# Index scores of a hybrid decoder layer: the last 16 prompt queries packed over 128 partitions, and the samples' index rounds with two key buffers

### Which function is being tuned?

```python
def indexer_scores(qi, wi, ki):
    s = jax.nn.relu(jnp.einsum('bqhd,bsd->bqhs', qi, ki))
    return jnp.einsum('bqhs,bqh->bqs', s, wi).astype(jnp.float32)
...
            scores = indexer_scores(qib, wib, ki)
            scores = jnp.where(kpos[None, None, :] <= qp[None, :, None], scores, -jnp.inf)
            vals, idx = lax.top_k(scores, k_top)
            return sparse_attend(qb, k[bidx, idx], v[bidx, idx], jnp.isfinite(vals))
...
        ki_past = cache_kidx_l[page_table].reshape(Bn, PAST_LEN, IDX_DIM).astype(ki.dtype)
        ki_all = jnp.concatenate([ki_past, ki], axis=1)
        scores = indexer_scores(qi, wi, ki_all)
```

### Which lines change?

- Index stage: the 16 last queries are scored before the blocks. Their 1,040 keys are cut in four runs of 260; each run has 32 partitions, so that one relu and one weighted sum per head handle 128 partitions of 260. The product is one plain fp32 matmul per head and run, in place of three split ones. Their mask is made on GpSimd, copied in by VectorE in the middle of the blocks; the copies that build the diagonal sample queries move there too. The repacking by DMA falls away.
- Sample index stage: two buffers for turned keys, and TensorE turns round r+1 before it scores round r. Weighted sums are done for two pairs of rounds at a time (after round 4 and at the end). The scores of the new keys come first, with buffers of their own. Eight relu buffers take the place of four; one buffer fewer holds gathered keys (24 for 25).
- The sample index stage and the gate stage share one block, with no barrier between them.
- Gate stage: the mask of the 16 queries is stored by 16 DMAs of 16 rows in place of 8 of 32. Its other lines change in their indentation only.

```diff
 # index_stage, TensorE
+                pe.wait_ge(roped, 3)
+                for h in range(NIH):
+                    j, odd = divmod(h, 2)
+                    half = slice(64 * odd, 64 * odd + 64)
+                    for c in range(PACK):
+                        last = pe.matmul(core.flat(short_bank(h), SHORTW)[NS * c:NS * c + NS, :],
+                                         core.qit[half, j, 1024:1024 + NS],
+                                         core.kit[half, SHORTW * c:SHORTW * (c + 1)], start=True, stop=True)
+                    last.then_inc(scored, 1)
+
                 pe.wait_ge(lo, 3)
-                pe.wait_ge(acc_free_d, 3)
...
-                    after(pe, relued, 2 * pair - 2 if qb < NT - 1 else 2 * pair)
+                    pe.wait_ge(relued, 2 * pair + 1 if pair < 2 else 2 * pair + 2)
...
 # index_stage, VectorE
+                for h in range(NIH):
+                    weigh(hd.short[:], relu[h % 2][:, 0:SHORTW], core.wshort[:, h:h + 1], h, h)
                 m = 0
                 for qb in blocks:
...
+                    if qb == QB0 + 1:
+                        dve.wait_ge(masked, 1)
+                        dve.tensor_copy(hd.short[96:128, own_keys], core.own_short[96:128, :])
+                        dve.wait_ge(own, 3)
+                        dve.wait_ge(swapped, 16 * 8)
...
 # index_stage, GpSimd
+                pool.wait_ge(summed, NIH)
+                pool.affine_select(out=core.own_short[:], in_=hd.short[:, own_keys], compare_op=ALU.is_ge, fill=NEG,
+                                   base=NS - 128, pattern=[[-1, QROWS[NT - 1]]], channel_multiplier=1).then_inc(masked, 1)
...
 # sample_index_stage, TensorE
+        def score(rnd):
+            after(pe, relued, rnd - 1)
+            if rnd == 1:
+                pe.wait_ge(new_relued, 1)
+            pe.wait_ge(copied_a, rnd + 1)
+            pe.wait_ge(copied_d, rnd + 1)
             for b4 in range(4):
+                last = pe.matmul(core.flat(4 + rnd % 2, 512)[32 * b4:32 * b4 + 32, :],
+                                 core.qibd[:, 4 * (rnd % 2) + b4, :], kt[rnd % 2][:, b4, :], start=True, stop=True)
+            last.then_inc(scored, 1)
...
+        def weigh(two):
+
+            pe.wait_ge(relued, 4 * two + 4)
+            if two == 1:
+                pe.wait_ge(own, 1)
+            for half in range(HALVES):
+                for sg in range(2):
+                    for q in (2 * two, 2 * two + 1):
+                        last = pe.matmul(core.flat(6 + half, 512)[32 * q:32 * q + 32, :], core.wsel[:, sg, half, :],
+                                         relu[2 * q + sg][:], start=(sg == 0), stop=(sg == 1))
+                last.then_inc(summed, 1)
...
+        turn(0)
+        score_new()
+        for rnd in range(rounds):
+            if rnd + 1 < rounds:
+                turn(rnd + 1)
+            score(rnd)
+            if rnd == 0:
+                weigh_new()
+            if rnd == LATE_WEIGHTS:
+                weigh(0)
+        weigh(1)
...
 # sample_index_stage, VectorE
+        for rnd in range(2, rounds):
+            copy(rnd)
+        place(0)
+        place(1)
+        dve.wait_ge(placed, HALVES * NGA // 2)
...
+def samples_to_gates(nc, core, hd, ahead):
+    with nc.Block() as block:
+        sample_index_stage(nc, core, hd, ahead, block)
+        gate_stage(nc, core, hd, ahead.w, block)
```

More of the change, by code:

```diff
@@ L65 @@
 _o = 0
-for _i in range(QB0, NT):
+for _i in range(QB0, NT - 1):
     SOFF[_i] = _o
@@ L917, in _, with weigh @@
                     dve.tensor_scalar(core.wsel[:, sg, :, :], owner[:, sg, :, :], core.wrow[:, sg:sg + 1], None, ALU.mult)
+                dve.memset(core.qibd[:].rearrange("p b n -> p (b n)"), 0.0).then_inc(own, 1)
+                dve.wait_ge(wi_copied, 1)
+                def weigh(s, rows, wi, h, done):
+                    dve.wait_ge(relued, done + 1)
+                    if h == 0:
+                        dve.tensor_scalar(s, rows, wi, None, ALU.mult).then_inc(summed, 1)
+                    else:
+                        dve.wait_ge(summed, done)
+                        dve.scalar_tensor_tensor(s, rows, wi, s, ALU.mult, ALU.add).then_inc(summed, 1)
+                for h in range(NIH):
+                    weigh(hd.short[:], relu[h % 2][:, 0:SHORTW], core.wshort[:, h:h + 1], h, h)
                 m = 0
@@ L963, in _, with sample_index_stage @@
                                        pattern=[[-1, k - 128 * qb]], channel_multiplier=1).then_inc(masked, 1)
-def sample_index_stage(nc, core, hd, ahead):
+def sample_index_stage(nc, core, hd, ahead, block):
     r = At(nc, hd.behind_scores, Map.END)
     keys = core.index_keys
-    relu = [r(f"sample_relu{s}", [128, 512]) for s in range(4)]
-    r0 = At(nc, Map.R0 + 3 * 4320, Map.R0 + 5 * 4320)
-    kt = r0("kidx_turned", [128, 4, 512])
+    rounds = keys.ROUNDS
+    relu = [r(f"sample_relu{s}", [128, 512]) for s in range(rounds)]
+    kt = [nc.alloc_sbuf_tensor_at(f"kidx_turned{x}", [128, 4, 512], F32, offset=Map.R0 + at) for x, at in enumerate((3 * 4320, 4320))]
+    r0 = At(nc, Map.R0 + 3 * 4320 + 8192, Map.R0 + 5 * 4320)
@@ new lines, in sample_index_stage, with _ @@
+    HALVES, LATE_WEIGHTS = 2, 4
+    sem = Sems(nc, None, "sx")
+    turned, copied_a, copied_d = sem("turned"), sem("copied_a"), sem("copied_d")
+    scored, relued, summed, placed, own = sem("scored"), sem("relued"), sem("summed"), sem("placed"), sem("own")
+    new_scored, new_relued, new_summed = sem("new_scored"), sem("new_relued"), sem("new_summed")
+    @block.gpsimd
+    def _(pool):
+        for n in range(keys.AHEAD, 4 * rounds):
+            old = keys.of(n)[1]
+            if old >= 0:
+                pool.wait_ge(turned, 2 * (old // 4) + old % 4 // 2 + 1)
+            keys.gather(pool, n)
+        for x in range(3):
+            ahead.lo(pool, x)
+        for x in range(rounds):
+            pool.wait_ge(keys.gathered[x], 16 * 4)
+        pool.wait_ge(summed, HALVES * NGA // 2)
@@ new lines, in _, with copy @@
+    @block.scalar
+    def _(act):
+        def copy(rnd):
+            act.wait_ge(turned, 2 * rnd + 1)
+            after(act, scored, rnd - 1)
+            act.activation(kt[rnd % 2][:, 0:2, :].rearrange("p b n -> p (b n)"), core.flat(0, 1024), ACT.Copy)\
+                .then_inc(copied_a, 1)
+        copy(0)
+        act.wait_ge(new_scored, 1)
+        act.activation(relu_new[:], core.flat(5, 2 * NS), ACT.Relu).then_inc(new_relued, 1)
+        for rnd in range(rounds):
+            if rnd + 1 < rounds:
+                copy(rnd + 1)
+            act.wait_ge(scored, rnd + 1)
+            act.activation(relu[rnd][:], core.flat(4 + rnd % 2, 512), ACT.Relu).then_inc(relued, 1)
+            ahead.hi(act, rnd - 3 if rnd >= 3 else 3)
@@ new lines, in _, with copy, place @@
+    @block.vector
+    def _(dve):
+        def copy(rnd):
+            dve.wait_ge(turned, 2 * rnd + 2)
+            after(dve, scored, rnd - 1)
+            dve.tensor_copy(kt[rnd % 2][:, 2:4, :].rearrange("p b n -> p (b n)"), core.flat(2, 1024)).then_inc(copied_d, 1)
+        def place(two):
+            rows = slice(64 * two, 64 * two + 64)
+            dst = hd.ss[rows, 0:SQ].rearrange("t (p j a) -> t a j p", j=pairs, a=HALVES)
+            sums = core.flat(6, 1024)[rows, :].rearrange("t (a j p) -> t a j p", a=HALVES, j=pairs)
+            for half in range(HALVES):
+                dve.wait_ge(summed, HALVES * two + half + 1)
+                dve.tensor_copy(dst[:, half], sums[:, half]).then_inc(placed, 1)
+        dve.memset(hd.ss[0:96, SQ:SSW], NEG)
+        copy(0)
+        copy(1)
+        dve.wait_ge(new_summed, 1)
+        dve.tensor_tensor(new[96:128, :], core.c["newkeep"][96:128, :], core.flat(6, NS)[96:128, :], ALU.mult)\
+            .then_inc(own, 1)
+        dve.wait_ge(own, 1)
+        dve.tensor_tensor(hd.ss[96:128, SQ:SSW], new[96:128, :], core.c["newfill"][96:128, :], ALU.add)
+        for rnd in range(2, rounds):
[3 more added lines that the diff above has]
+        dve.wait_ge(placed, HALVES * NGA // 2)
@@ new lines, in _ @@
+        @block.sync
+        def _(sp):
+            for n in range(3, A):
+                col = first[n % 3] + 128 * (n // 3)
+                w.fetch(sp, n, n % 3, [((0, 1024, 128), by_rows(win, slice(col, col + 128)))])
+            with sp.Fori(0, pairs) as i:
+                for part in range(6):
+                    j, n = 2 * i + part // 3, A + 6 * i + part
+                    col = 128 * j + (GBC, 0, GAC)[part % 3]
+                    if part % 3 == 1:
+                        col = (i + 1) * 256 + 128 * (part // 3) - 256
+                        w.fetch(sp, n, 1, [((0, CB * 128, 128), by_rows(wpb, bass.ds(col, 128)))])
+                    else:
+                        w.fetch(sp, n, part % 3, [((0, 1024, 128), by_rows(win, bass.ds(col, 128)))])
+            for m in range(2 + G):
+                n = B + m
+                if m < 2:
```

(270 more changed lines are left out.)

629 lines of the change are left out of this document (143 added, 486 removed).

### What did one profiled run look like?

The page is one execution under the profiler, slowest core; times in us unless marked ns, Lnnn a source line. Parts: engine busy times, 40 slices in busy tenths (PEclk is TensorE's granted clock), DMA queues, the critical chain, the costliest instruction groups (busy, mean ns, idle before and its releaser), DMA issues.

```text
span 1839.0 us, 30836 instructions
## 1 busy us (share of the span) xinstructions
PE 1716.4 (93%) x12025; PEld 1618.7 (88%) x12025; DVE 1262.2 (69%) x2309; ACT 683.4 (37%) x1215; POOL 341.5 (19%) x231
## 2 busy tenths in 40 slices
PE   5869999999999879988779999999999999999997
PEld 5734999999999857776579998999999999999997
DVE  5364767888888959867445378777777776664564
ACT  4243111121211146665542344333333333564453
POOL 1434143222222441122326300000000000000000
PEclk7969999999999879999889999999999999999999
DMA  7232221222222032343637312222222212876553
GB/s 265 67 90 79 57 58 30 70 81 76 82 82 59 15 104 66 120 139 137 216 109 262 102 52 81 82 83 82 71 72 83 93 59 99 265 231 204 161 179 114
DMA packets 162310, 201.28 MB, mean 109 GB/s; under 512 B 20105, under 2 KB 123497, under 8 KB 161761
## 3 DMA queue, kind: packets, MB, share of 16 engines
q1 hardware_dynamic: 143316, 125.91, 22.5%
q0 software_dynamic: 13888, 54.02, 8.7%
q10 hardware_dynamic: 4978, 19.59, 2.8%
HBM read 163.27 MB, written 35.61 MB: 108 GB/s over the span
## 4 chain that ended last, share of the span: by engine, by line
PE 55%; ACT 3%; DVE 2%; issue 2%; DMA 1%; POOL 0%; DVEq 0%; SPq 0%; ACTq 0%
PE ps L2319 24%; PE ps L2727 13%; PE ps L229 8%; PE ps L1910 3%; PE ps L1954 2%; PE ps L1892 2%; PE ps L1876 1%; PE ps L1965 1%; PE ps L1991 1%; DMA down_raw<-in_ffn_down 1%; ACT probs L2098 1%; PE ps L2715 0%; DVE probs_turned L2176 0%; ACT sample_probs L2060 0%; DMA gathered_kv<-in_cache_v,gather_rows 0%
## 5 line engine op out<-in xcount | busy, mean ns | idle before, releaser
L229 PE MATMUL ps<-act_hi,w_hi 128*128 128x358 f32 (+1 forms) x1080 | 360.9, 334 | 7.7 <-DVE act_lo L472 5.1
L2319 PE MATMUL ps<-operand_hi,up_P_hi 128*128 128x268 f32 x1232 | 354.6, 288 | 4.2 <-DVE xt L3248 3.8
L229 PE MATMUL ps<-act_lo,w_hi 128*128 128x358 f32 (+1 forms) x1080 | 355.0, 329 | 0.0
L229 PE MATMUL ps<-act_hi,w_lo 128*128 128x358 f32 (+1 forms) x1080 | 354.1, 328 | 0.0
L2319 PE MATMUL ps<-operand_lo,up_P_hi 128*128 128x268 f32 x1232 | 353.9, 287 | 0.0
L2319 PE MATMUL ps<-operand_hi,up_P_lo 128*128 128x268 f32 x1232 | 353.7, 287 | 0.0
L2319 PEld LDWEIGHTS ps<-operand_hi,up_P_hi 128*128 128x128 f32 x1232 | 234.3, 190 | 4.5 <-DVE up_P_lo L3152 4.5
L2319 PEld LDWEIGHTS ps<-operand_lo,up_P_hi 128*128 128x128 f32 x1232 | 234.0, 190 | 0.0
L2319 PEld LDWEIGHTS ps<-operand_hi,up_P_lo 128*128 128x128 f32 x1232 | 233.8, 190 | 0.0
L229 PEld LDWEIGHTS ps<-act_hi,w_hi 128*128 128x128 f32 (+1 forms) x1080 | 204.5, 189 | 10.2 <-issue 7.4
L229 PEld LDWEIGHTS ps<-act_lo,w_hi 128*128 128x128 f32 (+1 forms) x1080 | 205.1, 190 | 1.2
(11 more groups left out here) (422 smaller groups left out, 3200.6 us busy)
## 6 DMA issues: line engine op xcount, KB each, us to landing
down_raw<-in_ffn_down SPq DMA_DIRECT2D x132, 256.0 KB, 3.0
w_raw<-in_w_in SPq DMA_DIRECT2D x32, 512.0 KB, 3.8
w_raw<-in_ffn_up SPq DMA_DIRECT2D x48, 256.0 KB, 3.3
inner_save<-xt SPq DMA_DIRECT2D x22, 536.0 KB, 2.7
xt<-in_ffn_up SPq DMA_DIRECT2D x40, 256.0 KB, 3.3
inner_raw<-inner_save SPq DMA_DIRECT2D x44, 192.0 KB, 3.8
x_save<-xt SPq DMA_DIRECT2D x1, 4296.0 KB, 11.9
mix_b<-row ACTq DMA_DIRECT2D x8, 537.0 KB, 3.5
```

Of the source, the lines that this page charges most:

```text
L229: last = pe.matmul(core.acc(out_set)[0:rows, c, :], w(k), b(k)[:, c * CH:(c + 1) * CH], start=(i == 0 and n == 0), stop=(i == kblocks - 1 ...
L2319: last = pe.matmul(out[:, c, :], w[:, 128 * k:128 * k + 128], b(k)[:, cols], start=(name in OPENING and k == 0 and n == 0), stop=(k == 3 a ...
```

### How long did it take before?

| what | number |
|---|---|
| time, median of 3 runs (lowest to highest) | 1839.79 us (1839.76 to 1841.91) |
| the profiled execution's span | 1839.0 us |
| TensorE (PE) busy over the span | 1716.4 us, 93% |
| VectorE (DVE) busy over the span | 1262.2 us, 69% |
| ScalarE (ACT) busy over the span | 683.4 us, 37% |
| 95 to 119 us (index blocks): PE, DVE, ACT busy of 24.00 us; granted clock | 16.92, 19.37, 17.66 us; 0.86 |
| 119 to 132 us (the 16 queries): PE, DVE, ACT busy of 13.00 us; granted clock | 5.41, 7.05, 3.89 us; 0.50 |
| 132 to 175 us (sample rounds): PE, DVE, ACT busy of 43.00 us; granted clock | 41.31, 16.02, 15.11 us; 0.93 |
| 182.25 to 700 us (gate and part of what follows): PE, DVE busy of 517.75 us; granted clock | 495.21, 407.23 us; 0.97 |

### Did it help?

New time over old: 0.9895, so faster.

The kernel takes 1820.08 us after the change (median of 4 runs, 1818.24 to 1824.06) and 1839.84 us before. The ratio is 0.9895, with a 95% interval of 0.988 to 0.9909: 19.8 us, 1.05% faster.

What follows compares the result with a forecast made beforehand. The prediction took chains of waits in two stages before the gate stage, not one full engine, as the bound where the change acts. It summed 1839.8 - 7 (index) - 7 (sample) = 1826 us, range 1820 to 1833.

Steps and rivals of the forecast that it cites:

- the index stage: Before the sample rounds: last 16 queries done at a quarter of the width, ahead of the blocks; net about 7 us.
- the sample stage: 132.2 to 182.25 us: second key buffer, paired weightings and no barrier before the gate stage; sum about 7 us.
- the step that failed: Sample rounds: TensorE is nearly full, so the second key buffer saves only a few tenths of a us per round.
- Paired weightings: Sample stage: pairing the weightings saves some 2.5 us.
- The barrier: End of sample stage: without it, the 3.2 us from weighting to gate go, less about 1 us of waiting.
- the last relu: End of sample stage: waiting for it keeps about 1 us of the 3.2 us before the gate.
- the last mask and the barrier: End of index stage: the 11.8 us from 120.4 to 132.2 shrink to these, about 2 us.
- the work put ahead of the last block: Index stage, VectorE: four narrow passes, moved copies and a wait for GpSimd's mask behind sixteen gathers; 3 us estimated.
- The way to the other side: Gate stage: denser work lowers the granted clock, 0.97 to 0.94, costing 16 us, giving 1842; slower had chance 0.04.

### Why was the prediction right in direction and short by 6 us?

It forecast 1826 us, 14 us less; the kernel came down by 19.8 us to 1820.08, at the edge of the stated range of 1820 to 1833. Seven us each were forecast for the index stage and the sample stage. Up to the gate stage's first matmul, the traces show 4.2 and 16.0 us. That the time still fell inside the range, by 0.08 us, is luck: the sample stage gave 9 us more than forecast, and the index stage some 3 us less.

- **The main cause, and the step that failed:** Some 10 of the 19.8 us are that TensorE no longer waits in every sample round for VectorE's copy of the turned keys. The prediction had it that "TensorE is nearly full" in these rounds, "so the second key buffer saves only a few tenths per round". With the weightings paired, the second buffer was worth about 1.4 us per round (2.89 us; 4.37 with TensorE's order put back). Before, a round without a weighting was a chain of 4.26 us: transposes, VectorE's copy of 1.22 us, then the second pair of scoring matmuls. With the second buffer, TensorE turns the next round's keys while that copy runs. With TensorE's order alone put back, and buffers, weightings and the missing barrier kept, the kernel took 1833.05 us: 13.0 of the 19.8 us were gone, and each round waited 1.41 us for VectorE's copy (10.7 us in all; another 1.7 us came from a lower granted clock in the last weighting). The step failed because it took TensorE's busy time (41.0 of 42.5 us) for work. The matmul rows covered the wait: the first pair ran on while the second waited, and the scoring seemed to take 2.13 us. With one wait for both copies on the kernel before, the scoring took 1.06 us, TensorE showed 35.4 of 42.5 us busy, and the rounds were no shorter. The weight loads, busy 20.2 of the same 42.5 us, showed the wait for VectorE's copy: 0.93 us in three of the four rounds without a weighting at full clock, and 0.49 in the other, where ScalarE's copy was late as well.
- The Trainium skill's "Perfetto Trace Analysis", section "Identifying the Most-Contended Engine", says that the share of matmul busy time is no good measure of how close TensorE is to its peak, and names the busy share of the weight loads as one to use instead. The traces agree: matmuls 97% busy and weight loads 48% before; after, with 30% less time for the rounds, 99% and 63%.
- **Paired weightings, right:** 2.5 us forecast. Before, three weightings added 2.05 us to a round each and the last took 3.62, 9.8 us together; after, two take 7.1 us. Sixteen matmul records took 3.63 us where eight had taken 3.62; the two pairs of rounds that are weighted together write to different groups of output partitions. The Trainium skill's "TensorEngine Tiling (Array Packing)", section "Key Properties", says that such tiles work independently; by these rows they do. The 2.05 us are not all that a weighting costs: its 3.4 us covered the wait for the copy, so before the change three of the eight rounds had no such wait. The second buffer with the weightings left unpaired would therefore have shortened five rounds only, by about 7 us (an estimate, 5 times 1.37), and the pairing on top of it would be worth as much; no run shows this split.
- **The barrier, right in size:** 2.2 us forecast (3.2 less 1 for the last relu). With the barrier put back alone, TensorE reached the gate 2.0 us later behind its last weighting, and the median was 2.9 us higher. The last relu's wait was 0.71 us. But the 3.2 us were not the barrier alone: 2.17 of them were TensorE's wait for VectorE to place the last sums, ahead of the new keys' weighting, which the change moves into the first round. From the last large weighting's start to the gate it took 6.84 us before, 5.56 with the barrier put back and 3.55 after, which leaves 1.3 us for that move.
- **The index stage, too high:** 7 us forecast; with this part alone on the kernel before, the median fell from 1839.02 to 1835.83 us, and the ratio gives 4.2 us (2.4 to 5.9). The two traces say 4.2 as well, but the start of the rounds moves by 1.3 to 1.5 us between traces with the same index stage. About 2 us for the last mask and the barrier was right (125.9 to 128.04 us). What was mis-sized is the work put ahead of the last block: 3 us estimated, 5.5 measured. Of these, 3.70 us are VectorE's wait for GpSimd's mask, which stands behind sixteen gathers of about 1.4 us each; the prediction named the wait but gave it too little. With that wait moved behind the fourth block, the rounds began 3.0 us earlier. About 1.2 us are the moved copies. The four narrow passes cost only 0.5 us: most of them fell where VectorE had waited before (1.55 us ahead of its first block).
- **The way to the other side**, a lower granted clock in the gate stage, didn't come: 0.98 before and after from there to the end.

### What carries over to other kernels?

A TensorE that shows 97% busy may still wait in every round: look at the weight loads and at what ended their idle time, and ask which copy the last matmul of a round needs. Where a round goes transposes, copy, matmuls with one buffer, a second buffer pays only if the next round's transposes are issued ahead of this round's matmuls. Other work between the transposes and the matmuls hides the same copy, so the gains of taking it out and of turning early are not independent. Before a wait is moved to the middle of a stage, read how long the queue of the engine that releases it is: here a mask of 0.22 us, behind sixteen gathers, held VectorE up for 3.7 us.

### What did the runs show of the hardware that was not expected?

- The granted clock's rise isn't tied to the start of work alone. After the same 7.1 us of idle TensorE, the lower level (1.2 GHz) lasted 4.4 us of work in the kernel after, and about 9 us where the rounds started 3.0 us earlier (a granted clock of 0.50 over 4.52 us and 0.55 over the next 4.90), with TensorE busy throughout in both. That took back 2.2 us. What decided it was not tried.
- The sample rounds began 1.7 us behind the recorded end of GpSimd's last mask in all seven kernels that were run, 1.67 to 1.69 us: 130.55 to 132.22 us before, for example, 126.35 to 128.04 after, and 123.40 to 125.08 with VectorE's wait for the small mask moved later. If that mask releases the barrier, the copies that VectorE did there before cost nothing, and moving them cost their 1.2 us; this is read from the timelines and was not tested.
